# Gates, group products and forget gates computed with tokens on the partitions

**Profiler page.** The page is one execution under the profiler, slowest core; times in us unless marked ns, Lnnn a source line. Parts: engine busy times, 40 slices in busy tenths (PEclk is TensorE's granted clock), DMA queues, the critical chain, the costliest instruction groups (busy, mean ns, idle before and its releaser), DMA issues.

```text
span 1662.1 us, 28385 instructions
## 1 busy us (share of the span) xinstructions
PE 1315.4 (79%) x12544; PEld 928.1 (56%) x12544; DVE 567.2 (34%) x866; ACT 453.8 (27%) x581; POOL 125.2 (8%) x152
## 2 busy tenths in 40 slices
PE   6999999999999988656566566999987656566565
PEld 5888877998898854323223223788854323222222
DVE  7983676355576530000000001485520000000001
ACT  5336655443654311100001011554311101001011
POOL 0220000000305000000000000305000000000000
PEclk9999999999999998898988887999989898979888
DMA  8233343464444799999999999444899999999997
GB/s 284 102 128 134 133 152 138 171 216 165 152 153 178 303 418 424 426 427 425 426 425 427 428 424 410 149 146 179 330 421 422 426 425 428 426 424 428 425 426 306
DMA packets 87104, 516.56 MB, mean 311 GB/s; under 512 B 6513, under 2 KB 6641, under 8 KB 54513
## 3 DMA queue, kind: packets, MB, share of 16 engines
q1 hardware_dynamic: 83520, 509.20, 75.5%
q0 software_dynamic: 992, 3.42, 0.6%
q10 hardware_dynamic: 2512, 2.75, 0.5%
HBM read 514.30 MB, written 1.05 MB: 310 GB/s over the span
## 4 chain that ended last, share of the span: by engine, by line
DMA 45%; PE 43%; DVE 8%; issue 2%; ACT 2%; SPq 0%; DVEq 0%; ACTq 0%
DMA board<-in_w_down 21%; DMA board<-in_w_gate 15%; PE dense L1638 9%; PE dense L1640 8%; PE dense L1639 8%; DMA board<-in_w_up 5%; PE bank L2185 4%; PE bank L2215 3%; DMA ring<-in_w_up 2%; DVE ring_parts L1220 1%; DMA ring<-in_even_w_in 1%; PE dense L1655 1%; DVE board L1444 1%; DVE board L1435 1%; PE bank L2010 1%
## 5 line engine op out<-in xcount | busy, mean ns | idle before, releaser
L2185 PE MATMUL bank<-ring,board 128*32 128x256 f32 x2688 | 211.2, 470 | 152.2 <-DMA ring<-in_w_up 90.5
L2185 PEld LDWEIGHTS bank<-ring,board 128*32 128x32 f32 x2688 | 94.8, 129 | 262.2 <-DMA ring<-in_w_up 111.8
L1220 DVE TENSOR_TENSOR ring_parts<-ring,ring_parts 128x4096 fp32r<-128x4096 f32 (+1 forms) x44 | 184.3, 4193 | 105.2 <-ACT ring_parts L866 105.1
L1058 ACT ACTIVATE board<-bank 128x256 f32<-128x256 f32 x32 | 12.3, 384 | 735.2 <-PE bank L2185 735.2
L866 ACT ACTIVATE ring_parts<-ring 128x4096 fp32r<-128x4096 f32 (+1 forms) x48 | 165.1, 3443 | 134.0 <-DMA ring<-in_w_in 38.4
L1551 DVE TENSOR_TENSOR board<-board,bank 128x256 f32<-128x256 f32 x32 | 13.5, 421 | 550.5 <-ACT board L1058 550.5
L1638 PE MATMUL dense<-board_parts,ring_parts 128*128 128x256 f32 x528 | 152.2, 288 | 0.0
L1640 PE MATMUL dense<-board_parts,ring_parts 128*128 128x256 f32 x528 | 149.4, 283 | 0.0
L2185 PE MATMUL bank<-board 128*32 128x256 f32 x1408 | 101.2, 440 | 60.1 <-DMA board<-in_w_up 35.5
L1638 PE MATMUL dense<-ring_parts,board_parts 128*128 128x512 f32 x320 | 128.5, 402 | 0.2 <-DVE ring_parts L1220 0.2
L1639 PE MATMUL dense<-ring_parts,board_parts 128*128 128x512 f32 x320 | 124.7, 390 | 0.0
(11 more groups left out here) (341 smaller groups left out, 2060.3 us busy)
## 6 DMA issues: line engine op xcount, KB each, us to landing
ring<-in_w_gate SPq DMA_DIRECT2D x44, 2048.0 KB, 40.8
ring<-in_w_up SPq DMA_DIRECT2D x40, 2048.0 KB, 40.9
ring<-in_w_down SPq DMA_DIRECT2D x40, 2048.0 KB, 41.0
board<-in_w_up SPq DMA_DIRECT2D x24, 2048.0 KB, 40.4
board<-in_w_gate SPq DMA_DIRECT2D x20, 2048.0 KB, 40.8
board<-in_w_down SPq DMA_DIRECT2D x20, 2048.0 KB, 40.8
ring<-in_w_in SPq DMA_DIRECT2D x18, 2048.0 KB, 8.1
ring<-in_even_w_in SPq DMA_DIRECT2D x10, 2048.0 KB, 8.2
```

Source lines behind the costliest of these rows:

```text
L1220: tt(lo, slot_of(u), hi.bitcast(F32), ALU.subtract).then_inc(lo_done, 1)
L2185: last = mm(WB[0][32 * q:32 * q + 32, 256 * (j % 2):256 * (j % 2) + 256], xeT[:, 4 * (j // 2) + k, :], w[:, k * D + 256 * q:k * D + 256 * ...
```

**Old kernel.**

- median of 3 runs: 1660.69 us
- profiled execution, its own time: 1663.9 us
- its span: 1662.1 us
- TensorE busy: 1315.4 us (79%)
- VectorE busy: 567.2 us (34%)
- ScalarE busy: 453.8 us (27%)
- GpSimd busy: 125.2 us (8%)
- HBM read over the span: 514.30 MB, 310 GB/s
- chain that ended last: DMA 45%, PE 43%, DVE 8%

**Computes.**

```python
def odd_mixer(h, w_in, pool_w, pool_scale, w_out):
    u, gate = jnp.split(h @ w_in, [POOL_WIDTH], axis=-1)          # POOL_WIDTH = 2048
    y = multiscale_pool(u, pool_w, pool_scale)                    # 4 group products 512 x 512, then a scale per channel
    return (y * jax.nn.silu(gate)) @ w_out

def hybrid_mixer(xn, w_in, ret_g, hgrn_g, w_out, lb):
    ...
    proj = xn @ w_in                                              # 9 parts of 512 columns
    splits = np.cumsum(IN_WIDTHS)[:-1].tolist()
    rq, rk, rv, rg, hq, hf_fwd, hf_bwd, hi, hg = jnp.split(proj, splits, axis=-1)
    q = rotary(to_heads(rq, RET_HEADS), pos)
    k = rotary(to_heads(rk, RET_HEADS), pos) * (RET_HEAD_DIM ** -0.5)
    ...
    r_out = from_heads(rms_normalize(r_out)) * ret_g.astype(dt) * jax.nn.silu(rg)
    q2 = jax.nn.silu(to_heads(hq, HGRN_HEADS)) * (HGRN_HEAD_DIM ** -0.5)
    ...
    h_out = rms_norm(from_heads(h_out), hgrn_g) * jax.nn.silu(hg)
    return jnp.concatenate([r_out, h_out], axis=-1) @ w_out
```

**Patch.** The four gate units and four group products of the pooling mixer become token units; their gated product is transposed (group_turned), scaled per channel and split on the way out of PSUM. In the hybrid mixers all nine units are token units: the recurrence's queries and both forget gates are copied out as rows and transposed (rows_turned) ahead of Silu and Sigmoid. The two output gates multiply by token before the mixed rows are transposed. Retention's queries become the fourth unit instead of the first, and the transposes of retention's mixed rows move from the third to the fourth quarter of the first output unit. The diff is cut to its core; what is left out defines the buffers and semaphores and renumbers waits.

```diff
-            for lo in (0, 2048, 2560, 3072, 3584, 512, 1024, 4096, 1536):
+            for lo in (2048, 2560, 3072, 0, 3584, 512, 1024, 4096, 1536):
 ...
-            def tok_out(u, dst, lo, scale=1.0, d=None):
+            def tok_out(u, dst, lo, scale=1.0, d=None, func=ACT.Copy):
 
                 act.wait_ge(unit_done, u + 1)
-                s.activation(dst[:, :, lo:lo + 512], DP[u % 2 if d is None else d][:], ACT.Copy, scale=scale).then_inc(dense_out, 1)
+                s.activation(dst[:, :, lo:lo + 512], DP[u % 2 if d is None else d][:], func, scale=scale).then_inc(dense_out, 1)
 ...
-                t_out(18 + g, gT, 4 * g, ACT.Silu)
+                tok_out(18 + g, g_tok[:, g], 0, func=ACT.Silu)
             for g, more in enumerate(((24, 25), (26,), (27,), ())):
                 for u in more:
                     high_part(u)
-                act.wait_ge(gated, 4 * (g + 1))
-                s.activation(g_hi[:, 4 * g:4 * g + 4, :], gT[:, 4 * g:4 * g + 4, :], ACT.Copy).then_inc(g_hi_done, 1)
+                for b in range(2):
+                    act.wait_ge(gt_ps_odd, 2 * g + b + 1)
+                    for c in range(2):
+                        ch = 4 * g + 2 * b + c
+                        ins = s.activation(g_hi[:, ch, :], WB[(2 * g + b) % 4][:, c * S:(c + 1) * S], ACT.Identity,
+                                           scale=vc("pscale", ch))
+                    ins.then_inc(g_hi_done, 1)
 ...
-                tok_out(u, rq_tok, 0, d=0)
+
+                def turned_out(n, dst, func, scale=1.0):
+
+                    for b in range(2):
+                        act.wait_ge(hz_ps, 6 * l + 2 * n + b + 1)
+                        s.activation(dst[:, 2 * b:2 * b + 2, :], WB[2 * (n % 2) + b][:].rearrange("p (c s) -> p c s", c=2), func,
+                                     scale=scale).then_inc(hz_sb, 1)
+
+                tok_out(u, hg_rows[0], 0, d=0)
                 high_part(u + 3)
-                t_out(u + 1, qs, 0, ACT.Silu, d=1)
+                turned_out(0, qs, ACT.Silu)
                 for d in range(2):
+                    tok_out(u + 1 + d, hg_rows[1 + d], 0, d=1 - d)
+                    turned_out(1 + d, decays[:, 1 - d], ACT.Sigmoid)
+                    turned_out(1 + d, k2[:, d], ACT.Sigmoid, -1.0)
                     high_part(u + 4 + d)
-                    act.wait_ge(unit_done, u + d + 3)
-                    z = DP[d][:].rearrange("p b (c s) -> p (b c) s", c=2)
-                    s.activation(decays[:, 1 - d], z, ACT.Sigmoid).then_inc(dense_out, 1)
-                    s.activation(k2[:, d], z, ACT.Sigmoid, scale=-1.0).then_inc(dense_out, 1)
+                tok_out(u + 3, rq_tok, 0, d=1)
 ...
-                t_out(u + 7, hgT, 0, ACT.Silu, d=1)
+                tok_out(u + 7, hg_tok, 0, d=1, func=ACT.Silu)
 ...
-                t_out(u + 8, rgT, 0, ACT.Silu, d=0)
+                tok_out(u + 8, rg_tok, 0, d=0, func=ACT.Silu)
 ...
+                dve.wait_ge(dense_out, 16 + 4 + g + 1)
+                tt(g_tok[:, g], g_tok[:, g], DP[g % 2][:], ALU.mult).then_inc(gated, 1)
+
+                dve.wait_ge(gt_ps_odd, 2 * g + 2)
+                for b in range(2):
+                    dve.wait_ge(g_hi_done, 2 * g + b + 1)
+                    for c in range(2):
+                        ch = 4 * g + 2 * b + c
+                        ins = stt(g_lo[:, ch, :], WB[(2 * g + b) % 4][:, c * S:(c + 1) * S], vc("pscale", ch),
+                                  g_hi[:, ch, :].bitcast(F32), ALU.mult, ALU.subtract)
+                    ins.then_inc(g_lo_done, 1)
 ...
-                    dve.wait_ge(dense_out, DO + 4 + 2 * d)
+                    dve.wait_ge(hz_sb, 10 * l + 6 + 4 * d)
 ...
-                    gain, gate = ((f"ret_{l}", rgT), (f"hgrn_{l}", hgT))[k]
+                    gain = vc((f"ret_{l}", f"hgrn_{l}")[k])
                     for b in range(2):
                         dve.wait_ge(gm_ps, 4 * l + 2 * (1 - k) + b + 1)
                         both = slice(4 * k + 2 * b, 4 * k + 2 * b + 2)
-                        for c in range(2):
-                            own.go(stt(mT[:, 4 * k + 2 * b + c, :], WB[2 * (1 - k) + b][:, c * S:(c + 1) * S],
-                                       vc(gain, 2 * b + c), gate[:, 2 * b + c, :], ALU.mult, ALU.mult))
-                        own.settle()
+                        own.link(tt(mT[:, both, :], WB[2 * (1 - k) + b][:].rearrange("p (c s) -> p c s", c=2),
+                                    gain[:, 2 * b:2 * b + 2].unsqueeze(2).to_broadcast([P, 2, S]), ALU.mult))
                         own.link(v.tensor_copy(m_hi[:, both, :], mT[:, both, :]))
                         tt(m_lo[:, both, :], mT[:, both, :], m_hi[:, both, :].bitcast(F32), ALU.subtract).then_inc(gm_sb, 1)
 
-                dve.wait_ge(dense_out, DO + 10)
+                dve.wait_ge(dense_out, DO + 8)
+                dve.wait_ge(mix_tok, 4 * l + 2)
+                tt(mix[:, :, 512:1024], mix[:, :, 512:1024], hg_tok, ALU.mult).then_inc(hg_mixed, 1)
                 merge(1)
                 low_part(u + 10)
+                dve.wait_ge(dense_out, DO + 9)
                 dve.wait_ge(head_std, 2 * l + 2)
-                own.link(v.reciprocal(stat[:, 3, :], stat[:, 3, :]))
+                own.go(v.reciprocal(stat[:, 3, :], stat[:, 3, :]))
                 for j in range(NT):
-                    tt(mix[:, j, 0:512].rearrange("p (h n) -> p h n", h=RH), WB[2 + j][:].rearrange("p (h n) -> p h n", h=RH),
+                    own.go(tt(rg_tok[:, j, :], rg_tok[:, j, :], WB[2 + j][:], ALU.mult))
+                own.settle()
+                for j in range(NT):
+                    tt(mix[:, j, 0:512].rearrange("p (h n) -> p h n", h=RH), rg_tok[:, j, :].rearrange("p (h n) -> p h n", h=RH),
                        stat[:, 3, 4 * j:4 * j + 4].unsqueeze(2).to_broadcast([P, RH, P]), ALU.mult).then_inc(mix_tok, 1)
-                dve.wait_ge(dense_out, DO + 11)
                 merge(0)
 ...
-                t_unit(18 + g, (xT_r, x_lo), DP[g % 2], [[], [at(pooled, 3)], [], []] if g == 0 else ())
+                token_unit(18 + g, (xT_r, x_lo), DP[g % 2], [[], [at(pooled, 3)], [], []] if g == 0 else ())
+
+            def group_turned(g):
+
+                pe.wait_ge(gated, g + 1)
+                if g == 0:
+                    pe.wait_ge(mix_lo_done, 8)
+                if g >= 2:
+                    pe.wait_ge(g_lo_done, 2 * (g - 1))
+                for b in range(2):
+                    for c in range(2):
+                        for i in range(NT):
+                            last = tr(WB[(2 * g + b) % 4][:, (2 * c + i) * P:(2 * c + i + 1) * P],
+                                      g_tok[:, g, i, (2 * b + c) * P:(2 * b + c + 1) * P], ident)
+                    last.then_inc(gt_ps_odd, 1)
+
             for g in range(4):
                 if g < 2:
                     pe.wait_ge(dense_out, 16 + 8 - 1 + g)
                 else:
-                    pe.wait_ge(gated, 4 * (g - 1))
+                    pe.wait_ge(gated, g - 1)
                 pe.wait_ge(mix_lo_done, 2 * g + 2)
                 c = slice(4 * g, 4 * g + 4)
-                t_unit(22 + g, (mix_hi[:, c, :], mix_lo[:, c, :].rearrange("p c (i s) -> p c i s", i=NT)), DP[g % 2])
-            pe.wait_ge(gated, 12)
+                token_unit(22 + g, (mix_hi[:, c, :], mix_lo[:, c, :].rearrange("p c (i s) -> p c i s", i=NT)), DP[g % 2],
+                           [[], [], [at(group_turned, g - 1)], []] if g else ())
+            pe.wait_ge(gated, 3)
             for n in range(4):
-                pe.wait_ge(g_lo_done, n + 1)
+                pe.wait_ge(g_lo_done, 2 * n + 2)
                 rows_unit(26 + n, [[t[:, 4 * n + c, :] for c in range(4)] for t in (g_hi, g_lo)], n == 0, n == 3,
-                          [[], [], [lambda: pe.wait_ge(gated, 16)], []] if n == 0 else ())
+                          [[], [at(group_turned, 3)], [], []] if n == 0 else ())
 ...
+                def rows_turned(n):
+
+                    pe.wait_ge(dense_out, DO + n + 1)
+                    if n == 2:
+                        pe.wait_ge(hz_sb, 10 * l + 2)
+                    for b in range(2):
+                        for c in range(2):
+                            for i in range(NT):
+                                last = tr(WB[2 * (n % 2) + b][:, (2 * c + i) * P:(2 * c + i + 1) * P],
+                                          hg_rows[n][:, i, (2 * b + c) * P:(2 * b + c + 1) * P], ident)
+                        last.then_inc(hz_ps, 1)
+
+                ahead_of = {1: [[], [at(rows_turned, 0)], [], []], 2: [[], [at(rows_turned, 1)], [], []],
+                            3: [[], [at(rows_turned, 2)], [], []], 4: [[], [], [at(level, 0)], [at(level, 1)]],
 ...
-                    (token_unit if n in (0, 4, 5, 6) else t_unit)(u + n, (xT_r, x_lo2), DP[n % 2], ahead_of.get(n, ()))
+                    token_unit(u + n, (xT_r, x_lo2), DP[n % 2], ahead_of.get(n, ()))
 ...
```

(34 more changed lines are left out.)

**Effect.** Run time stayed within half a per cent, up by 0.2%.

The changed kernel took 1664.47 us (median of 15 runs, 1661.97 to 1666.91) where the kernel before took 1662.11 us in 15 runs: ratio 1.002, interval 1.0013 to 1.0027. By the ratio it is slower by about 3 us (the medians are 2.4 us apart; the ratios here are not simply quotients of two medians), inside the predicted range and on the edge of what was called no change.

A forecast was written before the change was run, and what follows sets the result against it. TensorE was taken as the limit at 330-600 and 1035-1200 us, then the expert weights' stream at the transfer limit. TensorE's work about cancels, waits lost and gained sum to about zero: 1661 us, range 1655 to 1667.

The forecast's parts named there:

- The sum: Whole kernel: TensorE work about cancels; 1.5 us lost per mixer, about as much gained in the tail, half hidden: about zero.
- a rotation: Mixers: GpSimd's rotation of retention's queries, about 16 us, now follows the fourth unit and overlaps the first levels; 1.5 us lost each.
- 3.6 us saved by wider products: Pooling layer: four gates and four half-size group products go from 256 to 512 columns, 6 x 0.6 us saved.
- 3.5 us of transposes: Pooling layer: 32 added transposes cost 3.5 us, taken from eight of this shape in 0.88 us.
- this about cancels: TensorE: 3.6 us saved in pooling and 3.0 us per mixer, against transposes of 3.5 us and 2.6 us.
- what remains are waits: After TensorE's work cancels: waits named in the first mixer, 1.5 us for the recurrence's chain and 1.3 us for scaled rows.
- 24 transposes of 2.64 us: Each mixer: 24 added transposes, put at 2.6 us in the prediction.
- three units that save 1.8 us: Mixers: part of the five units per mixer turned to 512 columns, 3.0 us saved per mixer in all.
- two of the five units save 1.2 us: Mixers: the other part of the five turned units, 3.0 us saved per mixer in all.
- the tail's wait of 1.3 us: First mixer's tail: TensorE waited 1.3 us for scaled rows; later transposes gain about 1.5 us per mixer there.
- the expert stream would hide half of the gain in the tail: Behind the mixers: expert weights stream at the transfer limit, hiding half of about 1.5 us gained per mixer in the tail.

**Why the prediction came close, and which terms were wrong.**

- **Outcome.** About zero was forecast (1661 us, 1655 to 1667, from 1660.69 us for the kernel before) and 1664.47 us measured against 1662.11 us, 0.2% slower (interval 0.13% to 0.27%). The sum was short of one term, a wait in the pooling layer. That the time still came within 4 us of the forecast is in part luck: 1.5 us per mixer was charged for a rotation that the changed kernel's profile does not show as lost, and that stood in for part of the missing wait.

- **Main cause of the slowdown.** The group transposes made TensorE depend, in the middle of the group products, on VectorE's gated product; on VectorE the third product stood behind a weight part of 4.33 us. TensorE waited 2.3 us for it, 2.7 us with a smaller wait for an earlier group, in a layer where it had waited for nothing before. With the pooling layer's half alone the kernel took 1664.54 us against 1660.26 us (ratio 1.0027). With only that weight part moved behind the product it took 1661.3 us against 1661.23 us (1.0001), and the whole change with the same move 1660.92 us against 1660.26 us (1.0003). The order on VectorE is the old one; before the change TensorE had no wait in that layer. The Trainium skill (TensorE: Matmul & The Clock Gate, Architectural detail: the array is 16× 32×32, not 1× 128×128) says that VectorE's queue is strictly first in, first out; the trace agrees, with the product starting at 370.93 us, at the end of the weight part that began at 366.60 us.

- **The step that failed.** The prediction set 3.6 us saved by wider products against 3.5 us of transposes and wrote that on TensorE this about cancels. That is right for TensorE's work: with the wait of 2.3 us removed the pooling stage took 148.07 us against 147.69 us, and 0.4 us of wait was left in it. The error was the next sentence, "what remains are waits", which was then filled from the mixers alone. The transposes' own wait was in the diff, and the order of VectorE's program would have pointed to it and bounded it: the 4.33 us weight part ahead of the product.

- **The clock.** In the profile of the changed kernel the granted clock fell to 0.67 and 0.76 for 6 us behind the wait, about 1.7 us of lost time (3 us x 0.33 and 3 us x 0.24), and the step of a product went from 0.23 to 0.43 us. With the pooling layer's half alone the wait was the same and the clock stayed at 1.00; the stage was 1.60 us shorter. The Trainium skill (TensorE: Matmul & The Clock Gate, What's actually happening) knows two clocks, 1.2 and 2.4 GHz; the steps of 0.43 and 0.23 us, a ratio of 1.9, about agree. Behind the layer the place of the lower clock differs too: 421 to 426 us in the kernel before, 431 to 441 us after the change. Two kernels with the pooling half alone differ only in the place of the weight part. Without the wait the pooling layer was 2.53 us shorter (148.07 against 150.60 us) and the stage behind it 1.61 us shorter (62.99 against 64.60 us); in that stage the clock stayed at 1.00 without the wait, and fell to 0.60 for 4 us with it. These are single executions: whether the wait brings the later fall, and how much of the median it makes, stays open.

- **The rotation of retention's queries.** The prediction charged 1.5 us per mixer because it would overlap the recurrence's levels. In the profile of the changed kernel this fell away: the first mixer's chain of levels on VectorE ran from 482.94 to 515.39 us before and from 490.06 to 522.54 us after, 32.5 us both times. The rotation runs from 478.5 to 494.2 us, mostly ahead of the chain; one product of the chain took 1.76 us there instead of 1.22 us, and the one behind it was back at its old time. GpSimd paid, as one of its operations shows beside VectorE's (start us, duration us, what):

```profile
480.92 4.96 DVE L1239 TENSOR_TENSOR ring_parts<-ring,ring_parts 128x4096 fp32r<-128x4096 f32 x1
481.56 4.93 POOL L726 TENSOR_TENSOR row_half<-board,con 128x256 f32<-128x256 f32 x1
```

  The Trainium skill (SBUF — State Buffer, SBUF: two separate sides) has a GpSimd operation that reads SBUF share one pair of ports with VectorE operations that have two inputs in SBUF, held by whichever starts first for a whole instruction. The trace agrees: a GpSimd operation of 0.73 us when undisturbed took 4.93 us and ended 0.6 us after VectorE's. It can be longer than one instruction: at 513.87 us another took 4.22 us while three VectorE operations of 1.2 us ran one after another. But the charge was not without reason. With the weight part moved, the same mixer's rotation of the keys met the chain of levels with VectorE as the loser: the chain took 34.8 us, TensorE waited 3.4 us for it instead of 1.3 us, and the stage took 112.67 us instead of 109.93 us. The recorded starts of the two engines lie 0.06 us apart there and 0.04 us in the changed kernel, where GpSimd was held up, so these records do not tell which engine will lose.

- **The mixers.** About zero was forecast for them and measured: with the mixers changed alone the kernel took 1660.15 us against 1660.26 us (ratio 1.0006, interval 0.9997 to 1.0015). The terms behind that zero came out differently. In the trace of that kernel the units up to the first level lost 1.2 us in the first mixer where the prediction's terms give 0.84 us (24 transposes of 2.64 us less three units that save 1.8 us): the transposes took 3.03 us. In the changed kernel one of them waited another 0.5 us for ScalarE. The part behind gained 2.5 us: there two of the five units save 1.2 us, and the tail's wait of 1.3 us is gone, as forecast. With the weight part moved as well that gain was lost again to the longer chain of levels. The sum said that the expert stream would hide half of the gain in the tail; no run shows it, since that stage scatters between the kernels by more than that (443.98 to 445.31 us). Summed from the norm behind the pooling layer to the end of the table, pairs of kernels with the same pooling layer give 4.2 us and 1.5 us gained by the mixers and 1.4 us lost, and the times show none of it, so whether the mixers gain stays open.

**What to carry to other kernels.**

When a step is put between products of a busy engine, list what it waits for and look where that stands in the other engine's program: a 4 us operation ahead of it that used to be free becomes a stall. Balance the work of an engine first, then go through every new wait in each layer that the diff touches, not only where waits were seen before. Two orders that differ in one line can be worth more than the rewrite: here the move of one weight part gave back what was lost, to within the interval (ratio 1.0003, 0.9994 to 1.0012).

**What was not expected of the hardware.**

- The same wait of 2.3 us on TensorE was followed by a lower clock (0.67 and 0.76 over 6 us) in one execution and by none (1.00) in another.
- A busy VectorE held up a GpSimd operation of 0.73 us to 4.93 us, while VectorE's own chain of 32.5 us did not lengthen. In another kernel with the same mixers GpSimd went first, six operations of VectorE took about 1.75 us instead of 1.2 us, and the chain took 34.8 us.
